# Up-products of all MLPs with the weights stationary and the activations moving

### What is the reference?

```python
# first block
hn = rmsnorm(h, norm2_w[l])
h = h + jnp.square(jax.nn.relu(hn @ w_ff1[l])) @ w_ff2[l]
...
# second block, layers 0 and 1
def _swiglu_ffn(x, w_gate_up, w_down):
    g, u = jnp.split(x @ w_gate_up, 2, axis=-1)
    return (jax.nn.silu(g) * u) @ w_down

h = h + 0.5 * _swiglu_ffn(_rms_norm(h, ffn1_norm[i]), ffn1_w_gate_up[i], ffn1_w_down[i])
...  # attention and convolution
h = h + 0.5 * _swiglu_ffn(_rms_norm(h, ffn2_norm[i]), ffn2_w_gate_up[i], ffn2_w_down[i])
```

### What does the change do?

For the up-products of all five MLPs the operands change places. A block of 128 weight columns is stationary and the activations move. The high and low parts of the activations now lie side by side in one tile `x2`, 512 columns per input block: one matmul with `w_hi` moves both, and a second with `w_lo` moves the 256 high columns alone and adds to the second half of the bank. The two halves of a bank are added at the eviction: ScalarE copies the second half to memory, VectorE adds the first. A chunk writes four banks of 256 + 256 columns, two of an accumulator and two that the attention products or the transposes also use. The results have channels in partitions and are not transposed. The row factor 1/rms is now along the free axis: it moves behind the down-product (squared in the first MLP, halved in the others), and for the gate it is multiplied in as a row `r_cols` that TensorE spreads over the partitions by two transposes once per gated MLP. ScalarE's and VectorE's steps are interleaved anew with the splitting of the weights.

```diff
-        x_rt, th, raw1, raw2, gate, x2_hi, x2_lo, diag = overlay(
+        x_rt, th, raw1, raw2, gate, x2, diag = overlay(
             ctx, [("x_rt", [P, KD, TAPS1 - 1 + S]), ("th", [P, KD // 2, S])],
             [("raw1", [NV1, P]), ("raw2", [LAYERS * NV2, P])],
-            [("gate", [P, 4, TT, COLS])], [("x2_hi", [P, KD, S], F32R), ("x2_lo", [P, KD, S], F32R)],
+            [("gate", [P, 4, TT, COLS])], [("x2", [P, KD, 2 * S], F32R)],
             [("diag", [P, 2 * KC, PAIRS_PE, QUAD])])
 
+
+        x2_hi, x2_lo = x2[:, :, 0:S], x2[:, :, S:2 * S]
...
-        turn = [ctx.enter_context(nc.psum_tensor(f"turn{i}", [P, 512], F32)) for i in range(2)]
+        turns = ctx.enter_context(nc.psum_tensor("turns", [P, 2, 512], F32))
+        turn = [turns[:, i, :] for i in range(2)]
...
+        def wide_sides(name, i, layer=None):
+
+            d = CHUNKS.at(name, 0, layer).slot(2)
+            return (acc[d], pair) if i % 2 == 0 else (acc[1 - d], turns)
...
+            def cross_out(side, dst, bank):
+
+                act.activation(dst, bank[:, :, S:2 * S], ACT.Copy).then_inc(s_cross[side], 1)
...
                 def silu_chunk(i, step=None):
-                    b = chunk_done(f"L{f}_up0", layer, step, i)
-                    rows_scaled(lambda t: silu[:, i % 2, t, :], lambda t: acc[b][:, t, 0:HALFW],
-                                ACT.Silu).then_inc(s_rl, 1)
+
+                    wait(act, s_gate_in, GATED.at(f"L{f}_hid", i + 1, layer, step, 2))
+                    act.activation(silu[:, i % 2, :, :], silu[:, i % 2, :, :], ACT.Silu).then_inc(s_rl, 1)
 
                 def hid_hi(i, step=None):
-                    turned_hi(g_hi, f"L{f}_hid", i, None, layer, step, 2, 2 * i if step is None else step * 4 + 2 * i)
-
-                split(f"L{f}_up1", layer, units=range(ahead, U))
-                wait(act, s_rstd, RSTD.at(f"L{f}_norm", 1, layer))
+
+                    wait(act, s_hid, HIDDEN.at(f"L{f}_hid", i + 1, layer, step, 2))
+                    at = 2 * i if step is None else step * 4 + 2 * i
+                    act.activation(g_hi[:, bass.ds(at, 2), :], hid2[:, i % 2, :, :], ACT.Copy).then_inc(s_hid_hi, 1)
+
+                def up_cross(i, step=None):
+
+                    wide_done(act, f"L{f}_up0", i, layer, step)
+                    for side, bank in enumerate(wide_sides(f"L{f}_up0", i, layer)):
+                        cross_out(side, (silu, hid2)[side][:, i % 2, :, :], bank)
...
-                scale = 0.5 if "dn" in parts[1] else 1.0
-                if at is not None:
-                    scale = stat[:, STATS[at]:STATS[at] + TT]
+                scale = 1.0 if at is None else stat[:, STATS[at]:STATS[at] + TT]
...
-            def square_chunk(i, step=None):
-
-                wait(dve, s_rl, HIDDEN.at("ff", i + 1, None, step, 2))
-                n = CHUNKS.at("f0", i, None, step, 2)
-                b = n.slot(2)
-                for t in range(TT):
-                    ins = dve.scalar_tensor_tensor(hid1[:, i % 2, t, :], acc[b][:, t, :], stat[:, t:t + 1],
-                                                   relu[:, i % 2, t, :], ALU.mult, ALU.mult)
-                ins.then_inc(acc_free[b], 1)
+            ffn = stat[:, STATS["ffn"]:STATS["ffn"] + TT]
+            link(dve.tensor_tensor(ffn, stat[:, 0:TT], stat[:, 0:TT], ALU.mult))
+
+            def wide_sum(side, dst, bank, count):
+
+                wait(dve, s_cross[side], count)
+                return dve.tensor_tensor(dst, bank[:, :, 0:S], dst, ALU.add)
+
+            def ff_sums(i, step=None):
+
+                for side, bank in enumerate(wide_sides("d0", i)):
+                    ins = wide_sum(side, tiles(relu[:, i % 2, side, :]), bank, HIDDEN.at("ff", i + 1, None, step, 2))
+                ins.then_inc(wide_free, 1)
+
+            def ff_squares(i, step=None):
+
+                wait(dve, wide_free, HIDDEN.at("ff", i + 1, None, step, 2))
+                dve.scalar_tensor_tensor(hid1[:, i % 2, :, :], relu[:, i % 2, :, :], 0.0, relu[:, i % 2, :, :],
+                                         ALU.max, ALU.mult).then_inc(s_hid, 1)
...
+                def gate_in(i, step=None):
+
+                    if i == 0:
+                        turn_read(dve, f"L{f}_r", 0, layer)
+                    gated = silu[:, i % 2, :, :]
+                    wide_sum(0, gated, wide_sides(f"L{f}_up0", i, layer)[0],
+                             HIDDEN.at(f"L{f}_hid", i + 1, layer, step, 2)).then_inc(s_gate_sum, 1)
+                    wait(dve, s_gate_sum, GATED.at(f"L{f}_hid", i + 1, layer, step, 2))
+                    dve.tensor_tensor(gated, gated, r_cols[:, :].unsqueeze(1).to_broadcast([P, 2, S]),
+                                      ALU.mult).then_inc(s_gate_in, 1)
+
                 def hid_chunk(i, step=None):
-                    wait(dve, s_rl, HIDDEN.at(f"L{f}_hid", i + 1, layer, step, 2))
-                    b = CHUNKS.at(f"L{f}_up0", i, layer, step, 2).slot(2)
-                    for t in range(TT):
-                        ins = dve.scalar_tensor_tensor(hid2[:, i % 2, t, :], acc[b][:, t, HALFW:COLS], stat[:, t:t + 1],
-                                                       silu[:, i % 2, t, :], ALU.mult, ALU.mult)
-                    ins.then_inc(acc_free[b], 1)
+
+                    wide_sum(1, hid2[:, i % 2, :, :], wide_sides(f"L{f}_up0", i, layer)[1],
+                             HIDDEN.at(f"L{f}_hid", i + 1, layer, step, 2)).then_inc(wide_free, 1)
+                    wait(dve, wide_free, HIDDEN.at(f"L{f}_hid", i + 1, layer, step, 2))
+                    wait(dve, s_rl, GATED.at(f"L{f}_hid", i + 1, layer, step, 2))
+                    dve.tensor_tensor(hid2[:, i % 2, :, :], hid2[:, i % 2, :, :], silu[:, i % 2, :, :],
+                                      ALU.mult).then_inc(s_hid, 1)
 
                 def hid_lo(i, step=None):
-                    turned_lo(g_hi, g_lo, f"L{f}_hid", i, None, layer, step, 2, 2 * i if step is None else step * 4 + 2 * i)
-
-                split(f"L{f}_up1", layer, units=range(ahead, U))
+
+                    wait(dve, s_hid_hi, HIDDEN.at(f"L{f}_hid", i + 1, layer, step, 2))
+                    at = 2 * i if step is None else step * 4 + 2 * i
+                    dve.tensor_tensor(g_lo[:, bass.ds(at, 2), :], hid2[:, i % 2, :, :],
+                                      g_hi[:, bass.ds(at, 2), :].bitcast(F32), ALU.subtract).then_inc(s_hid_lo, 1)
+
+                half_r = note(dve.tensor_scalar(ffn, stat[:, 0:TT], 0.5, None, ALU.mult))
+                dve.tensor_copy(r_rows[:, :, :], stat[:, 0:TT].unsqueeze(2).to_broadcast([P, TT, P])).then_inc(s_r_rows, 1)
...
-            def ff_turns(i, step=None):
-                n = CHUNKS.at("f0", i, None, step, 2)
-                wait(pe, acc_free[n.slot(2)], n.lap(2) + 1)
-                for m in range(2):
-                    turned("ff", 2 * i + m, pieces(hid1[:, i % 2, :, :], m), None, step, 4)
-
-            chunk("f0", x2_hi, x2_lo, ready=second_half("norm2", "o"))
+            def wide_chunk(name, i, hidden, chunk_slot, others_free, layer=None, step=None, ready=lambda kt: None):
+
+                d = CHUNKS.at(chunk_slot, 0, layer)
+                if i == 0:
+                    wait(pe, acc_free[d.slot(2)], d.lap(2))
+                    others_free(0)
+                elif i == 1 and step is None:
+                    wait(pe, acc_free[(d + 1).slot(2)], (d + 1).lap(2))
+                    others_free(1)
+                else:
+                    wait(pe, wide_free, HIDDEN.at(hidden, i - 1, layer, step, 2))
+                banks = [side[:, m, :] for side in wide_sides(chunk_slot, i, layer) for m in range(2)]
+                for unit in range(U):
+                    n = UNITS.at(name, i * U + unit, layer, step, 2 * U)
+                    if unit < U - 1:
+                        order = [(q, m) for q in range(UNIT_K) for m in range(4)]
+                    else:
+                        order = [(q, m) for m in range(4) for q in range(UNIT_K)]
+                    for q, m in order:
+                        kt = unit * UNIT_K + q
+                        if m == 0:
+                            ready(kt)
+                        if m == 0 and q == 0:
+                            wait(pe, lo_done, n + 1)
+                        cols = slice(m * P, (m + 1) * P)
+                        pe.matmul(banks[m], w_hi[:, n.slot(SPLIT), q, cols], x2[:, kt, :], start=kt == 0, stop=False)
+                        mm = pe.matmul(banks[m][:, S:], w_lo[:, n.slot(SPLIT), q, cols], x2[:, kt, 0:S],
+                                       start=False, stop=kt == KD - 1)
+                    mm.then_inc(unit_used, 1)
...
             def swiglu(f, layer, first=lambda kt: None, last=lambda kt: None):
 
-                def hid_turns(i, step=None):
-                    n = CHUNKS.at(f"L{f}_up0", i, layer, step, 2)
-                    wait(pe, acc_free[n.slot(2)], n.lap(2) + 1)
```

(136 more changed lines are left out.)

95 lines of the change are left out of this document (58 added, 37 removed).

### Where does the old version spend its time?

One profiled execution on the slowest core, in us unless ns is written; L12 is line 12 of the kernel. 1 busy time (PEld: TensorE's weight loads), 2 busy tenths in 40 slices (PEclk: granted clock), 3 DMA queues, 4 the chain that ended last, 5 costly groups with the idle time before them and its releaser, 6 DMA issues.

```text
span 1413.6 us, 20278 instructions
## 1 busy us (share of the span) xinstructions
PE 1401.6 (99%) x7556; PEld 1150.1 (81%) x7556; DVE 890.8 (63%) x1211; ACT 794.7 (56%) x1227; POOL 21.2 (1%) x32
## 2 busy tenths in 40 slices
PE   8999999999999999999999999999999999999997
PEld 7777788888888888887888888888888878888886
DVE  5877866655655556567855555655565678655655
ACT  7688755554355444477754443554444677544444
POOL 1100000000000000000000000000000000000000
PEclk9999999999999999999999999999999999999999
DMA  9833555655666665543566656566655434765660
GB/s 322 300 96 100 180 176 186 190 178 179 194 186 208 180 191 181 162 150 99 160 209 182 189 196 192 167 195 188 182 187 156 157 96 143 216 183 187 196 191 30
DMA packets 129576, 249.56 MB, mean 177 GB/s; under 512 B 8488, under 2 KB 11904, under 8 KB 129504
## 3 DMA queue, kind: packets, MB, share of 16 engines
q1 hardware_dynamic: 126912, 240.52, 55.2%
q0 software_dynamic: 2240, 7.73, 1.6%
q10 hardware_dynamic: 352, 0.32, 0.1%
HBM read 247.49 MB, written 1.05 MB: 176 GB/s over the span
## 4 chain that ended last, share of the span: by engine, by line
PE 99%; DVE 0%; ACT 0%; DMA 0%; issue 0%; ACTq 0%
PE acc L2227 29%; PE acc L2229 29%; PE acc L2228 29%; PE turn L2240 5%; PE pair L2649 2%; PE pair L2269 1%; PE turn L2294 1%; PE turn L2358 0%; PE pair L2339 0%; PE pair L2263 0%; PE acc L2770 0%; PE acc L2772 0%; PE acc L2771 0%; PE pair L2719 0%; PE pair L2301 0%; DMA ct<-in_tables 0%
## 5 line engine op out<-in xcount | busy, mean ns | idle before, releaser
L1341 DVE TENSOR_TENSOR w_lo<-stage,w_hi 128x1024 fp32r<-128x1024 f32 (+2 forms) x462 | 549.6, 1201 | 355.9 <-ACT w_hi L707 350.7
L707 ACT ACTIVATE w_hi<-stage 128x1024 fp32r<-128x1024 f32 (+2 forms) x462 | 476.0, 1042 | 446.6 <-PE acc L2229 445.9
L2227 PE MATMUL acc<-w_hi,x_hi 128*128 128x512 f32 (+2 forms) x1280 | 505.9, 395 | 0.9 <-DVE w_lo L1502 0.8
L2229 PE MATMUL acc<-w_hi,x_lo 128*128 128x512 f32 (+2 forms) x1280 | 494.9, 387 | 0.0
L2228 PE MATMUL acc<-w_lo,x_hi 128*128 128x512 f32 (+2 forms) x1280 | 494.7, 387 | 0.0
L2227 PEld LDWEIGHTS acc<-w_hi,x_hi 128*128 128x128 f32 x1280 | 240.8, 188 | 51.9 <-issue 5.2
L2229 PEld LDWEIGHTS acc<-w_hi,x_lo 128*128 128x128 f32 x1280 | 240.6, 188 | 49.7
L2228 PEld LDWEIGHTS acc<-w_lo,x_hi 128*128 128x128 f32 x1280 | 241.0, 188 | 44.7
L2227 PE MATMUL acc<-w_hi,g_hi 128*128 128x512 f32 x352 | 137.9, 392 | 0.0
L2228 PE MATMUL acc<-w_lo,g_hi 128*128 128x512 f32 x352 | 137.2, 390 | 0.0
L2229 PE MATMUL acc<-w_hi,g_lo 128*128 128x512 f32 x352 | 137.1, 390 | 0.0
(11 more groups left out here) (351 smaller groups left out, 1133.4 us busy)
## 6 DMA issues: line engine op xcount, KB each, us to landing
stage<-in_ffn_w_gate_up SPq DMA_DIRECT2D x176, 512.0 KB, 3.7
stage<-in_ffn_w_down SPq DMA_DIRECT2D x88, 512.0 KB, 4.3
stage<-in_w_in SPq DMA_DIRECT2D x64, 512.0 KB, 4.4
stage<-in_w_ff SPq DMA_DIRECT2D x64, 512.0 KB, 4.2
stage<-in_w_out SPq DMA_DIRECT2D x16, 512.0 KB, 4.1
stage<-in_w_ple_gate SPq DMA_DIRECT2D x16, 512.0 KB, 4.4
stage<-in_w_lru_up SPq DMA_DIRECT2D x8, 512.0 KB, 3.7
stage<-in_w_o SPq DMA_DIRECT2D x8, 512.0 KB, 4.6
```

Of the source, the lines that this page charges most:

```text
L707: act.activation(w_hi[:, n.slot(SPLIT), 0:t, 0:w], stage[:, n.slot(STAGE), 0:t, 0:w], ACT.Copy).then_inc(hi_done, 1)
L1341: dve.tensor_tensor(w_lo[:, n.slot(SPLIT), 0:t, 0:w], stage[:, n.slot(STAGE), 0:t, 0:w], w_hi[:, n.slot(SPLIT), 0:t, 0:w].bitcast(F32), AL ...
L2227: pe.matmul(dst, xh, wh, start=kt == 0, stop=False)
L2229: mm = pe.matmul(dst, xl, wh, start=False, stop=kt == last)
```

### How long did it take before?

| | before |
|---|---|
| measured time, median of 3 | 1415.71 us (1415.57 to 1416.2) |
| span of the profiled execution | 1413.6 us |
| TensorE matmuls busy | 1401.6 us, 99% |
| TensorE weight loads busy | 1150.1 us, 81% |
| VectorE busy | 890.8 us, 63% |
| ScalarE busy | 794.7 us, 56% |
| mean granted TensorE clock | 0.999 |
| DMA, mean over the span | 177 GB/s |

### What was predicted before the run?

TensorE, busy 1401.6 of 1413.6 us, was taken as the bound: 1415.7 - 28.4 (transposes gone) + 10.6 (extra instructions) + 1.2 (factor-row transposes) + 1 (waits) = 1400.1 us; predicted 1400.5 us, within 1396 to 1408.

### What happened to the run time?

New time over old: 0.9978, so close to no change.

The changed kernel takes 1412.49 us (median of 14 runs, 1409.58 to 1416.32), the kernel before 1415.72 us (14 runs, 1415.29 to 1416.55). The ratio is 0.9978, 95% interval 0.997 to 0.9986: faster by 0.22%, 3.2 us, where 15.2 us were forecast. The runs of the changed kernel lie 6.7 us apart, those of before 1.3 us. The profiled execution took 1414.56 us.

What follows compares the result with a forecast made beforehand.

Steps and rivals of the forecast that it cites:

- The transposes: TensorE's stream, hidden rows: 240 transposes at 0.099 us and 52 visits at 0.09 us go, freeing 28.4 us.
- The price of a pair: Up-products on TensorE: 0.2267 + 0.1196 us per 512- and 256-column pair, four pairs a block, +10.6 us over 416 blocks.
- the unhidden weight load: Rival, up-products: a short matmul between long ones takes 0.2 us, not 0.12; +133 us, about 1533 us; slower, chance 0.08.
- The factor row: Gated MLPs' first chunk: row wanted 8 us in, no lasting wait, at most 1 or 2 us at stage boundaries.
- VectorE and ScalarE: Beside TensorE's stream: both stay ahead; VectorE gains about 2 us per gated chunk, with room in 11 us.
- the 2.2 us that were allowed for the factor row and the waits: TensorE's stream: about 1.2 us for four pairs of factor-row transposes, and 1 us in the sum for waits.

### Why was the prediction wrong, and where?

The forecast was 1400.5 us (1396 to 1408), faster; the time is 1412.49 us, faster by 3.2 us, outside the range.

**The transposes.** The step said that taking 240 transposes of the hidden rows from TensorE frees 28.4 us, since TensorE is never idle. That held. In the trace before, the chunks of the up-products are 29 us longer than their 512-column matmuls alone. And a kernel with the same up-products, but no factor transposes and its matmuls in the order long, long, short, short, took 1400.27 us, 15.3 us less than before, with no wait of TensorE for another engine inside its chunks.

**The price of a pair.** The step took 0.2267 us for a 512-column and 0.1196 us for a 256-column matmul from streams of one length each, and so 10.6 us for the two extra instructions of each block. This is the term that was mis-sized most: it came out at 20.0 us. The prices add up only in one of two paces. A stream that alternates long and short ran at 0.3467 us a pair in the squared-ReLU MLP and at 0.3533 in all four gated ones, with the same instructions: 44 chunks x 0.213 = 9.4 us more.

It is not the unhidden weight load (the loading of the next stationary block, not covered by the matmul before it) that the forecast named as its rival, which would have cost 0.08 us a pair. The page "TensorE: Matmul & The Clock Gate" of the Trainium skill, section "LDWEIGHTS (loading the stationary operand)", gives P / 1.2 ns for P columns, so by estimate 107 ns for a load of 128. The trace has 188 ns for such a load, and the trace decides. Yet a stream of 256-column matmuls, each with a load of its own, starts one every 0.1196 us, so these 188 ns are hidden there. And with 320 columns behind which to hide the load, every stage ran at 0.380 us a pair, where the fast pace would have given 0.373. So an unhidden load does not explain the slow pace.

The pace changed only where the stream was interrupted, and was then kept for over 100 us. In the second gated MLP of each layer the two transposes of the factor row turned it from fast to slow, within the trace; with these transposes left out both stages stayed at 0.3467. In the first gated MLP of each layer the stream began slowly, and the interruptions there left it slow. With eight idle transposes put into two stages, one went from slow to fast and the other from fast to slow, again within one trace. With two long matmuls ahead of their two short ones every stage ran at 0.3483, and the time fell by 4.5 us with all work kept.

**The factor row.** The step said that the row is wanted 8 us into the first chunk and that no lasting wait follows, at most 1 or 2 us. It failed. In the first gated MLP of layer 0 TensorE asked for the row 9.6 us into the chunk, and in the first gated MLP of both layers the row came late even so: the sums of squares end as TensorE gets there, and a table load of 1.28 us, a root, a reciprocal and a copy follow. TensorE stood still 2.28 and 2.26 us, and behind the first stop the granted clock was at 1.2 GHz for 3.4 us, 1.5 us more. In the second gated MLP of each layer the row was in time. With an earlier row in its place both stops went, a new wait of 0.83 us each for ScalarE's copy came, and the time was 1410.04 us; without the row's transposes it was 1402.09 us.

**VectorE and ScalarE.** The step that their added work (91 and 46 us) stays hidden held, apart from the chain to the factor row.

**The main cause.** The change frees 28.4 us of TensorE's time and hands back nearly all of it to TensorE: 10.6 us for 832 more matmuls, 9.4 us for the slow pace of the alternating stream, and 7.2 us around the factor row (4.5 waits, 1.5 clock, 1.2 transposes). The sum gives 1414.5 us for the profiled execution, which took 1414.56. Against the forecast of 1400.5 us the median is 12.0 us too long, and the kernel at 1400.27 us, with the pace at 0.3483 everywhere and no factor transposes, takes 12.2 us less than the changed one. That it lands on the forecast is in part luck: its pair costs 0.0020 us more than forecast, 3.3 us in all, but it has none of the 2.2 us that were allowed for the factor row and the waits.

**What stays open.** Only one execution of each kernel has a trace, so the spread of the changed kernel, 1409.58 to 1416.32 us, is explained by inference. Faster executions fit stages that took the fast pace, as in the kernel without factor transposes, whose executions lie on two levels 2.6 us apart. The two slowest, 1415.72 and 1416.32 us, have a mean granted clock of 0.996 against 0.997 in the profiled one, which fits a clock drop behind the second stop too. Why TensorE has two paces here is open. The traces show a regularity without its reason: groups of 8 transposes turned the pace over 14 times of 14 (once of these to the slow pace), groups of 4 left it slow 17 times of 17, and groups of 2 did either.

### What carries over to other kernels?

When a kernel is bound by TensorE's stream, a price per matmul from a stream of one shape holds for that shape alone: time the mixed sequence in a trace before counting on it, and if shapes must mix, try grouping equal ones (two long, two short took 0.3483 us a pair in every stage, where one by one took 0.3467 or 0.3533). Two small instructions in such a stream can change what the next thousand cost: read the pace on both sides of them. If a factor moves from an eviction into TensorE's own stream, its whole chain of producers gets a deadline; trace it from the last sum, with the table load, before placing it. A stop may cost more than itself: behind one of two stops of 2.3 us the clock fell, for 1.5 us more.

### What did the runs show of the hardware that was not expected?

- One sequence of 512- and 256-column matmuls has two steady paces, 0.3467 and 0.3533 us a pair, at a granted clock of 1.00 in both stretches. It kept the one it had through a stage of over 100 us and changed only at an interruption: at transposes, or once in each layer at a wait of 0.83 us.
- With 512 and 320 columns only 0.380 us a pair was seen, in all five MLPs; with two long and two short in turn only 0.3483.
- Each of the three traces that have two stops of TensorE of 2.2 to 2.3 us (the changed kernel, the one with two long matmuls in turn, the one with 320 columns) shows the granted clock at 1.2 GHz for 3.4 us behind one of the two. Behind two stops of 0.83 us no drop was seen.
